# A hybrid attention and recurrence block on eight cores: layout and pacing of the first loads, no warm-up matmuls, two products moved

**Profiler page.** The page is one execution under the profiler, slowest core; times in us unless marked ns, Lnnn a source line. Parts: engine busy times, 40 slices in busy tenths (PEclk is TensorE's granted clock), DMA queues, the critical chain, the costliest instruction groups (busy, mean ns, idle before and its releaser), DMA issues.

```text
span 511.0 us, 7592 instructions; the slowest of 8 cores (506.2 to 511.0 us)
## 1 busy us (share of the span) xinstructions
PE 490.5 (96%) x3018; PEld 434.9 (85%) x3018; DVE 316.5 (62%) x478; ACT 272.3 (53%) x447; POOL 20.9 (4%) x34
## 2 busy tenths in 40 slices
PE   2999999989999999989999999999999999999997
PEld 0888999989898998979898888888888888888885
DVE  1586652689667287954856647668774666556513
ACT  2559543556665273666667742765655354535511
POOL 2200000000000004000000010000000000000000
PEclk9999999999999999998999999999999999999999
DMA  6994445020200202020004674554356435653002
GB/s 88 259 319 177 165 151 180 1 82 1 83 2 0 83 2 82 2 82 1 1 2 162 178 276 169 211 200 151 121 224 246 173 121 201 248 180 144 7 1 82
DMA packets 11554, 62.07 MB, mean 121 GB/s; under 512 B 1280, under 2 KB 1792, under 8 KB 4864
## 3 DMA queue, kind: packets, MB, share of 16 engines
q1 hardware_dynamic: 11520, 61.59, 35.2%
HBM read 60.54 MB, written 1.05 MB: 121 GB/s over the span
## 4 chain that ended last, share of the span: by engine, by line
PE 51%; issue 35%; ACT 4%; DVE 2%; DVEq 2%; POOLq 2%; DMA 2%; SPq 1%; POOL 0%; ACTq 0%
PE misc L946 12%; PE pj L877 8%; PE pj L878 8%; PE pj L879 8%; PE misc L947 6%; PE st_bank L946 4%; PE st_bank L947 2%; POOLq L617 2%; DMA x_raw<-xT 2%; DVEq L1226 1%; SPq L566 1%; DVEq L1251 1%; PE st_bank L991 1%; PE misc L1069 1%; DVE x_lo L1211 1%
## 5 line engine op out<-in xcount | busy, mean ns | idle before, releaser
L1182 DVE TENSOR_TENSOR w_lo<-w_raw,w_hi 128x2048 fp32r<-128x2048 f32 x44 | 99.7, 2290 | 44.5 <-ACT w_hi L668 44.5
L877 PE MATMUL pj<-x_hi,w_hi 128*128 128x256 f32 x320 | 94.3, 295 | 7.9 <-DVE w_lo L1196 7.8
L946 PE MATMUL misc<-h_lo_hi,w_hi 128*128 128x512 f32 (+1 forms) x272 | 95.1, 394 | 0.0
L878 PE MATMUL pj<-x_lo,w_hi 128*128 128x256 f32 x320 | 92.3, 288 | 0.0
L879 PE MATMUL pj<-x_hi,w_lo 128*128 128x256 f32 x320 | 92.2, 288 | 0.0
L668 ACT ACTIVATE w_hi<-w_raw 128x2048 fp32r<-128x2048 f32 x44 | 82.6, 1907 | 8.1 <-DMA w_raw<-w 7.8
L947 PE MATMUL misc<-h_lo_hi,w_lo 128*128 128x256 f32 (+1 forms) x272 | 75.3, 277 | 0.0
L877 PEld LDWEIGHTS pj<-x_hi,w_hi 128*128 128x128 f32 x320 | 63.1, 197 | 10.5 <-DVE w_lo L1196 9.4
L877 PE MATMUL pj<-w_hi,x_hi 128*128 128x512 f32 (+1 forms) x168 | 64.2, 382 | 0.5 <-DVE f_o L1225 0.5
L878 PEld LDWEIGHTS pj<-x_lo,w_hi 128*128 128x128 f32 x320 | 63.2, 198 | 0.0
L879 PEld LDWEIGHTS pj<-x_hi,w_lo 128*128 128x128 f32 x320 | 63.2, 197 | 0.0
(11 more groups left out here) (197 smaller groups left out, 736.4 us busy)
## 6 DMA issues: line engine op xcount, KB each, us to landing
w_raw<-w SPq DMA_DIRECT2D x44, 1024.0 KB, 5.2
x_raw<-xT SPq DMA_DIRECT2D x7, 1024.0 KB, 4.8
w_raw<-w SPq DMA_DIRECT2D x16, 256.0 KB, 9.5
x_mid<-x_own SPq DMA_DIRECT2D x1, 1024.0 KB, 6.4
y<-x_mid SPq DMA_DIRECT2D x4, 256.0 KB, 2.1
x_raw<-xT SPq DMA_DIRECT2D x3, 256.0 KB, 9.4
n2w<-n2w SPq DMA_DIRECT2D x1, 512.0 KB, 7.9
x_raw<-xT SPq DMA_DIRECT2D x2, 128.0 KB, 7.9
```

The costliest lines, as they stand in the source:

```text
L877: pe.matmul(to, still[0], moving[0], start=start, stop=False, skip_group_check=True)
L878: pe.matmul(to, still[0], moving[1], start=False, stop=False, skip_group_check=True)
L946: pe.matmul(halves[:, :, rows], still_hi, h2_both[:, :, k, rows], start=start, stop=False, skip_group_check=True)
L1182: dve.tensor_tensor(w_lo[s][:], w_raw[s][:], w_hi[s][:].bitcast(F32), ALU.subtract).then_inc(w_ready, 1)
```

**Timings so far.**

| what | value |
|---|---|
| time, median of 3 runs | 514.41 us (513.43 to 514.43) |
| profiled execution, its own time | 513.12 us |
| its span, slowest core | 511.0 us |
| TensorE matmuls (PE) busy | 490.5 us, 96% |
| weight loads (PEld) busy | 434.9 us, 85% |
| VectorE (DVE) busy | 316.5 us, 62% |
| ScalarE (ACT) busy | 272.3 us, 53% |
| DMA mean over the span | 121 GB/s |

**Task.**

```python
h = _rmsnorm(x, norm1_w[layer])
proj = h @ w_in[layer]
qa, ka, va, qb, fb, ib, gb = jnp.split(proj, SPLIT_POINTS, axis=-1)
ya = _swa_sink_attention(qa, ka, va, q_norm_w[layer], k_norm_w[layer], attn_sinks[layer])
yb = _hgrn2(qb, fb, ib, gb, lower_bounds[layer], hgrn_gnorm_w[layer])
x = x + (jnp.concatenate([ya, yb], axis=-1) @ w_out[layer]).astype(x.dtype)
h = _rmsnorm(x, norm2_w[layer])
gate, up = jnp.split(h @ w_gate_up[layer], 2, axis=-1)
x = x + ((jax.nn.silu(gate) * up) @ w_down[layer]).astype(x.dtype)
```

**Modification.** The parts of the first four chunks, and the core's own tokens, get tensors of their own in device memory, in which each part is one contiguous piece. Of the constants only the 8 columns of the first norm's weights (`n1w`, moved to the front) are loaded ahead of the first parts; the other 339 columns follow behind the own tokens. A part is issued once the part four places ahead of it has been multiplied; KV, the next round's tokens, QA0, QA1 and Q0 wait for counts of the same semaphore. The seven warm-up matmuls go. Near the feed-forward part, the split of GU1 moves ahead of the last output products on ScalarE, and the last two of the 16 early pairs go between the two transposing steps of the second half.

```diff
-WARM_UP = 7
+WARM_UP = 0
+PARTS_AHEAD = 4
+CHUNK_AFTER = {"KV": 8, "QA0": 11, "QA1": 13, "Q0": 16}
+X1_AFTER = 10
...
-CONST_WIDTH = {"ident": P, "n1w": KT, "gnw": 1, ...
+CONST_WIDTH = {"n1w": KT, "ident": P, "gnw": 1, ...
...
-    add(("wl", FFN_CHUNKS[0]))
+    add(("wl", FFN_CHUNKS[0]), ("wh", FFN_CHUNKS[1]))
...
-    add(("wo", 3, 1, 1), ("xa", 1, 1), ("wh", FFN_CHUNKS[1]), ("xb", 1), ("gu_early",), ("xd", 1), ("wl", FFN_CHUNKS[1]), ("h2", 1, 0), ("h2", 1, 1), ("hl", 1, 0), ("hl", 1, 1))
+    add(("wo", 3, 1, 1), ("xa", 1, 1), ("xb", 1), ("gu_early", 0, 2 * KT - 2), ("xd", 1), ("wl", FFN_CHUNKS[1]))
+    add(("h2", 1, 0), ("gu_early", 2 * KT - 2, 2 * KT), ("h2", 1, 1), ("hl", 1, 0), ("hl", 1, 1))
...
+            elif name in CHUNK_AFTER:
+                sp.wait_ge(first_part_used, CHUNK_AFTER[name])
...
         def load_part(name, k):
-            sp.dma_start(w_raw[SLOT[name]][:, PART[k]], dram["w"][CHUNKS.index(name), :, PART[k]]).then_inc(first_w_loaded[name][k], 16)
-
-        sp.dma_start(consts[:], dram["consts"]).then_inc(consts_in, 16)
+            part = KH * FIRST.index(name) + k
+            if part >= PARTS_AHEAD:
+                earlier = part - PARTS_AHEAD
+                sp.wait_ge(first_part_used, earlier + 1 if earlier < 2 * KH - 1 else earlier)
+            sp.dma_start(w_raw[SLOT[name]][:, PART[k]], dram["w_first"][FIRST.index(name), k]).then_inc(first_w_loaded[name][k], 16)
+
+        sp.dma_start(consts[:, 0:KT], dram["consts"][:, 0:KT]).then_inc(n1w_in, 16)
...
-                        sp.dma_start(x_raw[s][:, k0:k1, :], dram["xT"][r, :, k0:k1, :]).then_inc(first_x_loaded[part], 16)
+                        sp.dma_start(x_raw[s][:, k0:k1, :], dram["x_first"][k0:k1].rearrange("k p t -> p k t")).then_inc(first_x_loaded[part], 16)
                         for k in range(k0, k1):
                             load_part(FIRST[k // KH], k % KH)
+                    sp.dma_start(consts[:, KT:], dram["consts"][:, KT:]).then_inc(consts_in, 16)
...
+                    else:
+                        sp.wait_ge(first_part_used, X1_AFTER)
...
                             if half == 1 and h == heads[-1] and k == KH - 1:
                                 last.then_inc(pj_full, 1)
+                            elif g == groups[-1] and h == heads[-1]:
+                                last.then_inc(first_part_used, 1)
```

More of the change, by code:

```diff
@@ L76 @@
 N_SLOTS = 10
-CONST_WIDTH = {"ident": P, "n1w": KT, "gnw": 1, "qk_weight_T": 2, "qk_weight": 2 * ROPE, "sink": N_KV * 4, "lb": 2 * HG,
+CONST_WIDTH = {"n1w": KT, "ident": P, "gnw": 1, "qk_weight_T": 2, "qk_weight": 2 * ROPE, "sink": N_KV * 4, "lb": 2 * HG,
                "rope": (TT + 1) * 2 * ROPE, "penalty": CHUNK}
@@ L475, in build_in @@
     gu_bank = [st_bank] + [misc[(MISC_AT[("h2", 0, 1), ""] + i) % N_MISC] for i in range(N_MISC)]
-    consts_in, causal_in = sem("consts_in"), sem("causal_in")
+    n1w_in, consts_in, causal_in = sem("n1w_in"), sem("consts_in"), sem("causal_in")
     w_loaded = [sem(f"w_loaded{s}") for s in range(N_SLOTS)]
     first_w_loaded = {name: [sem(f"{name}_part{k}_loaded") for k in range(KH)] for name in FIRST}
-    first_w_hi_ready, first_w_ready = sem("first_w_hi_ready"), sem("first_w_ready")
+    first_w_hi_ready, first_w_ready, first_part_used = sem("first_w_hi_ready"), sem("first_w_ready"), sem("first_part_used")
     x_loaded = [sem(f"x_loaded{s}") for s in range(2)]
@@ L588, in _ @@
                         sp.wait_ge(pj_full, proj_done("G", 0))
-                    sp.dma_start(x_raw[s][:], dram["xT"][r]).then_inc(x_loaded[s], 16)
+                    else:
+                        sp.wait_ge(first_part_used, X1_AFTER)
+                    sp.dma_start(x_raw[s][:], dram["xT"][r - 1]).then_inc(x_loaded[s], 16)
             elif kind == "xmload":
@@ L660, in _ @@
         use_table(EXP_TABLE)
-        act.wait_ge(consts_in, 16)
+        act.wait_ge(n1w_in, 16)
         for step in PLAN:
@@ L693, in _ @@
                 r = step[1]
+                if r == 0:
+                    act.wait_ge(consts_in, 16)
                 ps = wait_misc(act, step)
@@ L1134, in _ @@
                 pe.wait_ge(s0_ready, 1)
[L1135 to L1139, removed]
+                for n in range(*step[1:]):
+                    up, k = n // KT, n % KT
+                    if up == 0 and k % KH == 0:
+                        wait_misc_read(pe, ("h2", 0, k // KH))
+                    gate_up_product(0, up, k, slice(0, P), start=(k == 0), stop=False)
             elif kind == "gu":
@@ L1172, in in_chunks @@
             return tile[:].rearrange("p h (c s) -> p (h c) s", s=CHUNK)
-        dve.wait_ge(consts_in, 16)
+        dve.wait_ge(n1w_in, 16)
         dve.wait_ge(pool_set, 1)
@@ L1199, in _ @@
                 r = step[1]
+                if r == 0:
+                    dve.wait_ge(consts_in, 16)
                 dve.wait_ge(squared, len(FIRST_X) + r)
@@ L1516, in laid_out @@
         "w": np.stack([chunk(name) for name in CHUNKS]),
+        "w_first": np.stack([chunk(name).reshape(P, KH, -1).transpose(1, 0, 2) for name in FIRST]),
         "causal": causal[:, None, :].astype(np.uint32),
@@ L1535, in laid_out @@
         each.append({
-            "xT": np.stack([turned[core - r] if r <= core else empty for r in range(ROUNDS)]),
+            "x_first": turned[core].transpose(1, 0, 2),
+            "xT": np.stack([turned[core - r] if r <= core else empty for r in range(1, ROUNDS)]),
             "x_own": blocks[core].reshape(TT, P, D).transpose(1, 0, 2),
```

**Estimate beforehand.** The prediction took the load of the first parts to bound the kernel where the change acts first. From 514.4 us it took 2.5 for the start and 0.5 for the moved pairs: 511.4 us, between 508.9 and 514.3.

**Outcome.** The edit cost 0.84% of the run time.

The change made the kernel slower: 518.34 us (517.92 to 518.77) against 514.08 us, a ratio of 1.0084 with a 95% interval of 1.0066 to 1.0102. All eight cores agree: their spans lay between 506.2 and 511.0 us before and between 513.0 and 515.9 us after.

A forecast was written before the change was run, and what follows sets the result against it.

The forecast's parts named there:

- The pacing should be hidden: At the first parts' loads: the wait on the part four places ahead costs nothing, four parts covering issue, landing and split.
- landing of 9.5 us: Time a first part took to land in the kernel before; claimed to be mostly queueing behind other parts.
- the term of 5.7 us: At the first parts: four parts of 12 matmuls, 1.4 us each, give 5.7 us for issue, landing and split.
- The forecast's sum: Whole kernel: 514.4 us less 2.5 for the start and 0.5 for the moved pairs, 511.4 us.
- The start was forecast 2.5 us earlier: Before TensorE's first product at 12.50 us: constants taken from ahead of the first weight part, contiguous layout included, save 2.5 us.
- Zero for the warm-up: At TensorE's start: removing the warm-up matmuls costs zero, the slow phase then moving with the first product.
- The moved pairs should win 0.5 us: Second half's transposes: two pairs cover part of the 1.2 us wait for transposed tokens, saving 0.5 us.
- The forecast way to slower: At the first parts: 7.0 us round trip against 5.7, three rounds losing 3.9 us, giving 515.3 us; slower had chance 0.10.

**Why the prediction was wrong.**

The kernel was forecast at 511.4 us and took 518.3. The main cause is the wait that holds each part back until the part four ahead of it has been used: with all these waits out and the rest of the change kept, the kernel took 506.2 us (two runs), 12 us less, and 8 us less than before the change.

**The pacing should be hidden: wrong, and this is the step that failed.** The wait was put at nothing, since four parts of 1.4 us, 5.7 us, were to cover issue, landing and split. That the landing of 9.5 us was mostly queueing was right: held back, a part lands in 3.9 us in the median. But two things are wrong.

First, the term of 5.7 us. When a part has been used up and the load four places behind it is released, only three parts are left in hand, 4.3 us of work. In the trace after, the third part's last product starts at 14.45 us, the seventh part is issued at 14.77, its copy starts at 19.56, and TensorE can use it at 20.97: 6.2 us from release to use (14.73 to 20.97), against three parts that keep TensorE busy until 19.5. That is a gap of 1.5 us. With a distance of eight parts in place of four no such gap is left and the kernel took 510.6 us.

Second, the queue behind. SyncE issues in order, so a part held back holds back all that follows: it waited 19.5 us in all for TensorE on the slowest core, where between 8 and 32 us the DMA engines fell from 307 GB/s before to 174 after, and KV, the weight chunk of the keys and values that follows the parts, was issued at 30.6 us in the mean over the cores instead of 22.5. The forecast's sum stopped at the last part. A delay of KV and what follows it, with no part held back, took the kernel from 506.2 to 513.3 us: KV's own split comes late, and both ScalarE and VectorE do their work on KV ahead of the read of the F product that frees the bank for the KV product. In the changed kernel TensorE stood 3.8 to 6.2 us for this on every core. Putting KV ahead of the held parts did not help (518.7 us, against 518.3): the stall moved to the parts. What is lost is transfer time: without any pacing the DMA engines are busy all through that stretch (share 0.99 to 1.01), and with it 0.55 to 0.69 of it.

The Trainium skill, "DMA: Bandwidth & Descriptors", section "Anatomy of one DMA — SWDGE (gpsimd) path", says that the DMA engines don't wait on semaphores: any such wait is on the issuing sequencer, before the transfer is dispatched. The trace agrees for these loads, which SyncE issues: the 19.5 us stand in SyncE's queue, and from 8 to 32 us the DMA engines of that core are idle for 0.37 of the time.

**The half-speed stretches were not in the sum at all.** After the gap of 2.1 us before 32.02 us, products of 512 columns that had been 0.23 us apart are 0.43 apart from 33.59 to 36.58 us; after the gap of 4.8 us, those of 256 columns are 0.21 apart, not 0.12, from 45.49 to 50.4 us. That is TensorE at the lower of its two levels, 1.2 instead of 2.4 GHz (the granted clock is 0.50 from 45 to 50 us), and worth about 1.4 + 2.2 us (an estimate: each stretch less what it would take at the closer spacing). Together with the gaps (1.6 + 2.1 + 4.8) that makes 12.1 us on this core, of the 14.5 us by which its work on the second block starts earlier without the pacing (sums of squares at 52.6 against 67.1 us).

**The start was forecast 2.5 us earlier: the right sign, too small, and for the wrong reason.** The first product came 3.9 us earlier in the mean over the cores (11.7 to 7.8 us). The forecast reckoned mostly with the constants leaving the head of the queue. With the constants late and the old layout it came at 11.7 us, as before; the contiguous pieces brought it to 7.8 us. The constants had not held the parts up: in the first 8 us the kernel before moved 63 GB/s in the mean over the cores and the old layout with late constants 41, a difference that the constants' own 0.17 MB fill. Without pacing the contiguous pieces are worth 9 us in the time (515.3 against 506.2), since the later parts and KV come sooner too.

The Trainium skill, "Perfetto Trace Analysis", section "Contiguity and DMAs", states that contiguity only matters within an SBUF partition line. The runs here differ from it: with the same rows of 2 KB for each partition, weight parts that are contiguous over the partitions, together with the own tokens in contiguous pieces, moved 140 GB/s in the first 8 us against 48, and the measurement decides.

**Zero for the warm-up: the slow phase did move with the first product, but the warm-up was not taken out alone.** TensorE left the slow spacing 3.4 to 6.3 us after its first real product on the cores before, and 2.9 to 5.7 us after. One thing stays open: the kernel with neither pacing nor the new layout was still 0.3% slower than before (1.0008 to 1.0054), though its first product came at the same time and the moved pairs gained. Its work on the second block starts 1.3 us later in the mean (60.9 against 59.6); 0.8 us of that is a longer wait for the F product (1.4 against 0.6 us in the mean), and it left the slow spacing after 5.3 us in the mean against 4.7. The missing warm-up and the late constants are both candidates.

**The moved pairs should win 0.5 us: right in kind and about in size.** The wait for the second half's transposed tokens fell from 1.2 us to 0.2 to 0.4 on every core, and the stretch from the second block to the end, in which they stand, from 449.2 to 448.8 us in the mean over the cores. They were not moved alone.

**The forecast way to slower** had this mechanism, a round trip longer than the work in hand, but at 7.0 us against 5.7, where the trace has 6.2 against 4.3, and with nothing behind the parts; it gave 515.3 us, and the time was 518.3.

**What to carry to other kernels.**

A load that waits until a buffer n places ahead has been *used* leaves only n - 1 buffers of work to hide issue, landing and split; and in an in-order queue the price is paid by everything behind it, so follow the queue to its first consumer on the critical path before pricing a wait. Pacing transfers has to buy something, and here it bought nothing: the first product was as early with the whole queue filled. Lay the first pieces out contiguously in device memory, even if each partition's row was long enough already.

**What the runs showed of the hardware.**

- At the start of the kernel, addresses mattered at unchanged row length of the weights: parts as 128 rows of 2 KB at steps of 8 KB against one run of 256 KB, 48 against 140 GB/s in the first 8 us, at nearly the same DMA share (0.55 and 0.58). From 8 to 32 us the same core moved 296 and 318 GB/s. The weights and the own tokens, whose rows became 1 KB throughout, changed together, so their shares are not told apart.
- A gap of 2.1 us in TensorE's work was followed by half speed 1.6 us after work had resumed; the granted clock reads 0.69 from 32 to 36 us there. In the first microseconds of work the column can mislead: with products of 256 columns 0.21 us apart it reads 0.50 on core 1 before (10 to 14 us) but 1.00 on core 1 after (8 to 12 us), so there the spacing has to be read.
